# A depthwise convolution that accumulates in PSUM instead of SBUF, and small products that move to spare columns

**Profile.** The page is one execution under the profiler, slowest core; times in us unless marked ns, Lnnn a source line. Parts: engine busy times, 40 slices in busy tenths (PEclk is TensorE's granted clock), DMA queues, the critical chain, the costliest instruction groups (busy, mean ns, idle before and its releaser), DMA issues.

```text
span 2964.3 us, 37748 instructions
## 1 busy us (share of the span) xinstructions
PE 2556.6 (86%) x14370; PEld 2403.5 (81%) x14370; DVE 1416.6 (48%) x2149; ACT 536.7 (18%) x680; POOL 1438.2 (49%) x593
## 2 busy tenths in 40 slices
PE   7799799996646469987677999999779999999998
PEld 7689769996646469976544579999779999999997
DVE  1521289999999970089656721221262221221212
ACT  2223551110000001241134520000120011001101
POOL 3432204446887874658012335655564455444542
PEclk6899899997868779989569999999989999999999
DMA  6122201132212124321220025653101111111112
GB/s 250 39 55 67 82 3 48 43 94 72 73 51 64 58 69 119 101 93 43 78 75 22 11 82 188 225 161 133 42 15 50 43 35 46 50 46 35 42 46 79
DMA packets 258050, 217.08 MB, mean 73 GB/s; under 512 B 10529, under 2 KB 236931, under 8 KB 257725
## 3 DMA queue, kind: packets, MB, share of 16 engines
q1 hardware_dynamic: 222164, 127.29, 14.8%
q10 hardware_dynamic: 35817, 88.84, 9.1%
HBM read 163.90 MB, written 52.20 MB: 73 GB/s over the span
## 4 chain that ended last, share of the span: by engine, by line
PE 67%; DVE 12%; POOL 11%; issue 5%; DMA 2%; ACT 2%; SPq 0%; DVEq 0%; ACTq 0%; POOLq 0%
PE acc L1566 57%; POOL whi L519 10%; PE acc L1841 2%; DVE mx L1428 1%; PE acc L1534 1%; DVE score L1200 1%; DVE st L1109 1%; DMA raw<-in_w_in_dram 1%; PE acc L1792 1%; PE acc L1578 1%; PE aux L1587 1%; PE acc L1816 1%; POOL wlo L522 1%; PE acc L1787 1%; DVE probs L1424 1%
## 5 line engine op out<-in xcount | busy, mean ns | idle before, releaser
L1566 PE MATMUL acc<-xa,whi 128*128 128x364 f32 x4176 | 1054.9, 334 | 196.9 <-POOL wlo L522 185.6
L519 POOL TENSOR_TENSOR whi<-raw,one 128x1024 fp32r<-128x1024 f32 (+2 forms) x201 | 604.3, 3006 | 806.7 <-PE acc L1566 801.9
L1566 PEld LDWEIGHTS acc<-xa,whi 128*128 128x128 f32 x4176 | 754.2, 192 | 199.9 <-POOL wlo L522 186.3
L1566 PE MATMUL acc<-xa,wlo 128*128 128x364 f32 x2088 | 694.5, 333 | 0.0
L1566 PE MATMUL acc<-xb,whi 128*128 128x364 f32 x2160 | 535.9, 329 | 3.4 <-POOL wlo L522 3.4
L522 POOL TENSOR_TENSOR wlo<-raw,whi 128x1024 fp32r<-128x1024 f32 (+2 forms) x201 | 435.0, 2164 | 15.7
L1566 PEld LDWEIGHTS acc<-xa,wlo 128*128 128x128 f32 x2088 | 400.1, 192 | 0.0
L1566 PE MATMUL acc<-xf,whi 128*128 128x364 f32 x1536 | 382.1, 330 | 6.3 <-issue 6.3
L1566 PEld LDWEIGHTS acc<-xb,whi 128*128 128x128 f32 x2160 | 384.0, 189 | 3.8 <-POOL wlo L522 3.8
L1566 PE MATMUL acc<-xb,wlo 128*128 128x364 f32 x1080 | 355.3, 329 | 0.0
L1274 DVE SCALAR_TENSOR_TENSOR st<-apad,wdwT,st 128x559 f32<-128x559 f32 x480 | 342.3, 789 | 0.0
(11 more groups left out here) (251 smaller groups left out, 2618.5 us busy)
## 6 DMA issues: line engine op xcount, KB each, us to landing
raw<-in_w_in_dram SPq DMA_DIRECT2D x72, 512.0 KB, 3.8
wmod<-in_w_ada_dram SPq DMA_DIRECT2D x32, 512.0 KB, 4.7
raw<-in_w_dram SPq DMA_DIRECT2D x32, 512.0 KB, 4.1
raw<-in_w_dram SPq DMA_DIRECT2D x64, 256.0 KB, 2.8
gate_d<-st ACTq DMA_DIRECT2D x24, 546.0 KB, 3.6
st<-gate_d ACTq DMA_DIRECT2D x24, 546.0 KB, 4.9
m_d<-st ACTq DMA_DIRECT2D x16, 546.0 KB, 3.6
st<-m_d ACTq DMA_DIRECT2D x16, 546.0 KB, 5.6
```

Of the source, the lines that this page charges most:

```text
L519: nc.gpsimd.tensor_tensor(whi[:, s, 0:k, 0:m], part, one[:, 0:1].unsqueeze(2).broadcast_to([P, k, m]), ALU.mult).then_inc(w_hi, 1)
L1566: last = nc.tensor.matmul(acc[0:m, s, c, 0:CW], w[:, s, k, 0:m], x[:, half, k, CW * c:CW * (c + 1)], start=(k == 0 and p == 0), stop=(k == ...
```

**Timings so far.**

- median of 3 runs: 2963.36 us (2963.22 to 2965.72)
- span of the profiled execution: 2964.3 us
- TensorE matmul busy: 2556.6 us, 86%
- VectorE busy: 1416.6 us, 48%
- GpSimd busy: 1438.2 us, 49%
- ScalarE busy: 536.7 us, 18%
- DMA: 217.08 MB, mean 73 GB/s
- mean granted TensorE clock: 0.908 of full speed

**Task.**

```python
mod = jax.nn.silu(c) @ W['w_ada'] + W['b_ada']              # adaLN, for c_prompt and c_sample
sh1, sc1, g1, sh2, sc2, g2 = jnp.split(mod[:, None, :], 6, axis=-1)
h = rms_norm(x, W['g_norm1']) * (1 + sc1) + sh1
a_in, b_in, q, k, v, qi, ki, wi, gl = split_cols(h @ W['w_in'])
a = a_in[..., :D_CONV] * jax.nn.sigmoid(a_in[..., D_CONV:])
hist = zeros(B, CONV_W - 1, D_CONV) if cache is None else cache[3]
apad = jnp.concatenate([hist, a], axis=1)
new_conv = apad[:, -(CONV_W - 1):]
a = causal_dwconv(apad, W['w_dw'], W['b_dw'])               # 31 taps, 1024 channels
y_a = jax.nn.silu(layer_norm(a, W['ln_c_g'], W['ln_c_b'])) @ W['w_pa']
gates = jax.nn.sigmoid(gl)                                  # 3 x 1024 columns of the projection
u = jax.nn.gelu(b_in)[..., :D_GMLP]
```

**Modification.**

1. The prompt's part of a row (1024 columns) accumulates in PSUM: half h in the bank `aux[:, h, :]`, 512 columns each. The tap order and the waits are as before. The column range between prompt and sample is no longer computed.
2. The sample's part (64 columns) is made in two halves of 32 columns: one TENSOR_TENSOR multiplies a view of 32 x 31 (32 windows of 31 neighbours, shifted by one each) with the broadcast taps, and one reduction sums each group of 31. The bias is added when the sums are copied into the row. Semaphore `conv_sm` orders these.
3. The row goes back with one copy out of PSUM, one TENSOR_SCALAR of 4 columns and one of 64.
4. The loop over rows is unrolled in the program.
5. Since `aux` is taken, `modulate` writes to columns 400 and 401 of the first bank of the tile's own `acc` set (the tile uses 364 columns of that bank), and it runs ahead of the tile's `gemm` instead of behind it. ScalarE copies the two columns to SBUF (`mod_raw`) ahead of each evacuation: 32 small instructions. VectorE's `modulation` reads `mod_raw` and waits for the last evacuation instead of the last `modulate`. TensorE no longer waits for `hist_ok`.

```diff
@@ ScalarE, gates (the same for u, with 6 * KT + 2 * j and GELU)
                     wait(act, gate_st[j], 16 * i)
+                    nc.scalar.activation(mod_raw[:, bass.ds(4 * i + 2 * j, 2)],
+                                         acc[:, (N_GATE + j) % 2, 0, MODC:MODC + 2], ACT.Copy)
                     nc.scalar.activation(chunks(stage(j)), product((N_GATE + j) % 2), ACT.Sigmoid).then_inc(ev_act, 1)
@@ VectorE
-            with dve.Fori(0, KT) as i:
...
+            TAPS = list(range(2, CONV_W)) + [0]
+            SAMPLE = CONV_N - DEC
+            for i in range(KT):
+                row, tap = apad[:, i, :], wdwT[:, i, :]
+                bias = par[:, R_BDW + i:R_BDW + i + 1]
+                sums, terms = st[:, 4, 0:DEC], st[:, 4, DEC:DEC + DEC // 2 * CONV_W].rearrange("p (n w) -> p n w", w=CONV_W)
+                def sample_terms(half):
+                    first = row[:, SAMPLE + DEC // 2 * half:SAMPLE + DEC // 2 * half + 1]
+                    windows = bass.AP(first.tensor, first.offset, [list(first.ap[0]), [1, DEC // 2], [1, CONV_W]])
+                    nc.vector.tensor_tensor(terms, windows, tap.unsqueeze(1).broadcast_to([P, DEC // 2, CONV_W]),
+                                            ALU.mult).then_inc(conv_sm, 1)
+                def sample_sums(half):
+                    dve.wait_ge(conv_sm, 4 * i + 2 * half + 1)
+                    nc.vector.reduce_sum(sums[:, DEC // 2 * half:DEC // 2 * (half + 1)], terms, AX_X).then_inc(conv_sm, 1)
...
-                for a, b in halves:
-                    nc.vector.tensor_scalar(conv[:, a:b], row[:, 1 + a:1 + b], tap[:, 1:2], par[:, bass.ds(i + R_BDW, 1)],
+                for half in range(2):
+                    nc.vector.tensor_scalar(aux[:, half, :], row[:, 1 + 512 * half:513 + 512 * half], tap[:, 1:2], bias,
                                             ALU.mult, ALU.add).then_inc(conv_ch, 1)
-                        nc.vector.scalar_tensor_tensor(conv[:, a:b], row[:, w + a:w + b], tap[:, w:w + 1], conv[:, a:b],
+                for m, w in enumerate(TAPS):
+                    if m in (0, 4):
+                        wait(dve, conv_sm, 4 * i + m // 2)
+                        sample_terms(m // 4)
+                    if m in (2, 6):
+                        sample_sums(m // 4)
+                    for half in range(2):
+                        dve.wait_ge(conv_ch, 2 * CONV_W * i + (2 * m + half + 1))
+                        nc.vector.scalar_tensor_tensor(aux[:, half, :], row[:, w + 512 * half:w + 512 * half + 512],
+                                                       tap[:, w:w + 1], aux[:, half, :], ALU.mult, ALU.add).then_inc(conv_ch, 1)
                 dve.wait_ge(conv_ch, 2 * CONV_W * i + 2 * CONV_W)
-                nc.vector.tensor_scalar(row[:, 0:SEQ], conv[:, 0:SEQ], 1.0, None, ALU.mult)
-                nc.vector.tensor_scalar(row[:, TOK:NT], conv[:, 0:NT - TOK], 0.0, None, ALU.mult)
-                nc.vector.tensor_copy(row[:, SEQ:TOK], conv[:, CONV_N - DEC:CONV_N]).then_inc(conv_ok, 1)
+                nc.vector.tensor_copy(row[:, 0:SEQ].rearrange("p (b n) -> p b n", b=2), aux[:, :, :])
+                dve.wait_ge(conv_sm, 4 * (i + 1))
+                nc.vector.tensor_scalar(row[:, TOK:NT], sums[:, 0:NT - TOK], 0.0, None, ALU.mult)
+                nc.vector.tensor_scalar(row[:, SEQ:TOK], sums, bias, None, ALU.add).then_inc(conv_ok, 1)
-            dve.wait_ge(ada_mm, ADA1 + MODS - MOD1)
-            modulation(aux[:, 0, 0:2 * (MODS - MOD1)], MOD1, MODS, 4, gain2, M_SC2, R_GN2)
+            dve.wait_ge(ev_act, N_VG)
+            modulation(mod_raw[:, :], MOD1, MODS, 4, gain2, M_SC2, R_GN2)
@@ TensorE
-                    last = nc.tensor.matmul(aux[:, 0, bass.ds(4 * i + 2 * j, 2)], wmod[j][:, k, :], cT[:, :, k],
+                    last = nc.tensor.matmul(acc[:, (N_GATE + j) % 2, 0, MODC:MODC + 2], wmod[j][:, k, :], cT[:, :, k],
                                             start=(k == 0), stop=(k == KT - 1))
-            pe.wait_ge(hist_ok, 1)
                     pe.wait_ge(ev_act, 2 * i + (N_GATE + j - 1))
+                    modulate(i, j)
                     gemm(2 * i + (N_GATE + j), (N_GATE + j) % 2, xa)
-                    modulate(i, j)
```

More of the change, by code:

```diff
@@ L219, in hybrid_stream_step @@
         ri = put("ri", [P, H])
+        mod_raw = put("mod_raw", [P, 2 * (MODS - MOD1)])
+        MODC = 400
         assert at[0] <= nc.sbuf_usable_end, at[0]
@@ L264, in hybrid_stream_step @@
         hist_ld, hist_tr, hist_ok = sem("hist_ld"), sem("hist_tr"), sem("hist_ok")
-        conv_ch, conv_ok = sem("conv_ch"), sem("conv_ok")
+        conv_ch, conv_sm, conv_ok = sem("conv_ch"), sem("conv_sm"), sem("conv_ok")
         gate_st = [sem("gate_st0"), sem("gate_st1")]
@@ L809, in _ @@
                     act.wait_ge(gate_st[0], 32 * i + (16 * j + 16 * 3 * KT // 2))
+                    nc.scalar.activation(mod_raw[:, bass.ds(4 * i + (6 * KT + 2 * j), 2)],
+                                         acc[:, (N_U + j) % 2, 0, MODC:MODC + 2], ACT.Copy)
                     nc.scalar.activation(chunks(stage(0)), product((N_U + j) % 2), ACT.Gelu_apprx_tanh).then_inc(ev_act, 1)
@@ L1265, in _ @@
                 for m, a in enumerate((SEQ, APW - HIST)):
-                    nc.vector.tensor_scalar(ctail[:, bass.ds(i, 1), m:m + 1, :].rearrange("p a b n -> p (a b n)"),
-                                            row[:, a:a + HIST], 1.0, None, ALU.mult)
-                for a, b in halves:
-                    nc.vector.tensor_scalar(conv[:, a:b], row[:, 1 + a:1 + b], tap[:, 1:2], par[:, bass.ds(i + R_BDW, 1)],
+                    nc.vector.tensor_scalar(ctail[:, i, m, :], row[:, a:a + HIST], 1.0, None, ALU.mult)
@@ L1270, in _ @@
+                for half in range(2):
+                    nc.vector.tensor_scalar(aux[:, half, :], row[:, 1 + 512 * half:513 + 512 * half], tap[:, 1:2], bias,
                                             ALU.mult, ALU.add).then_inc(conv_ch, 1)
-                for m, w in enumerate(list(range(2, CONV_W)) + [0]):
-                    for c, (a, b) in enumerate(halves):
-                        dve.wait_ge(conv_ch, 2 * CONV_W * i + (2 * m + c + 1))
-                        nc.vector.scalar_tensor_tensor(conv[:, a:b], row[:, w + a:w + b], tap[:, w:w + 1], conv[:, a:b],
-                                                       ALU.mult, ALU.add).then_inc(conv_ch, 1)
+                for m, w in enumerate(TAPS):
[8 more added lines that the diff above has]
+                                                       tap[:, w:w + 1], aux[:, half, :], ALU.mult, ALU.add).then_inc(conv_ch, 1)
```

**Forecast.** It took TensorE's 186 us of waits for GpSimd's split as the bound during the convolution. Means at 1082.1 instead of 1267.38 us save 185.3: 2964.3 becomes 2779.0 on the profile, 2778 us as median; range 2762 to 2805 (0.68).

**Effect.** Run time went down by 6.7%.

| | before | changed |
|---|---|---|
| median | 2964.54 us (2963.22 to 2966.08, 4 runs) | 2768.65 us (2761.51 to 2774.43, 4 runs) |
| span of the profiled execution | 2964.3 us | 2769.2 us |
| mean granted TensorE clock | 0.908 | 0.938 |

The changed kernel takes 0.9329 of the time before (95% interval 0.9308 to 0.9350), 195.9 us less by the medians and 195.1 us less by the spans. The forecast was 2778 us, 9.4 us above the median.

What follows compares the result with a forecast made beforehand.

Steps and rivals of the forecast that it cites:

- The split: GpSimd's line 519 in the convolution: held 34.8 to 38.8 us by VectorE's two-input SBUF reads, TensorE idle 186 us meanwhile.
- To the end of the run: Convolution: a back-to-back run of VectorE instructions reading two SBUF tensors, 60 in 42.8 us, shuts GpSimd out until it ends.
- TensorE's side, 202 us: Tiles during the convolution: 186 us of idle time and some 16 of slow clock go; last tile ends at 1057.6.
- VectorE's row, 49.6 us: One convolution row on VectorE takes 49.6 us, before 52.4; eight rows end the convolution at 1074.4.
- row without meetings: One convolution row on VectorE without waits for GpSimd: its terms sum to 48.0 us.
- meetings with GpSimd, per row: VectorE's waits where products, tails and short instructions meet GpSimd: 1.6 us per row, least 0, most 9.6.
- From the last row to the means, 7.7 us: Behind the convolution, the same steps as before take 7.7 us, so the LayerNorm means start at 1082.1.
- The moved products: Modulate ahead of its gemm: no added matmuls, weights in time, ScalarE's copies (0 to 3.7 us each) hidden.
- The fixed cost per access to PSUM: Rival 1, convolution: STT loses its overlap and takes 742 ns, 37 us more over 480, total 2815 us; chance 0.15.
- The remaining lock: Rival 2, convolution: any STT still shuts GpSimd out; 2941 us with two tiles per row, some 2830 with three; chance 0.10.
- Two passes of the bank: Rival 3, convolution: in-place accumulation needs two passes, rows take 81.6 us, total 3034; chance 0.05.
- The quicker VectorE: Rival 4, convolution: rows of 47.7 us or less, TensorE sets the end, total 2763; chance included in the forecast's 0.68.

**Why the prediction was right, step by step.**

**The split was what TensorE waited for, and the cause was two reads from SBUF: right, and shown.** Line 521 has a median of 1.89 us and a maximum of 2.48, the chain goes through it no more, the clock is 1.00. The runs with two reads and one read, each with the write on the other side, separate the reads from the write. "To the end of the run" was too simple. With two reads a run of 48 STT can also let GpSimd in (74.7 us for the last row of the kernel with the sum in SBUF), and a hole of 0.15 us ends the hold-up. My inference held only for runs issued without a hole in which GpSimd arrives late. The rule by the number of inputs was also too narrow: in the earlier trace rows the copy of line 1277 has one input and takes 2.27 us beside a split, and 0.69 us in the kernel with a fill behind each fifth tap, where it meets none. A copy within SBUF contends too. The prediction used this (its short instructions "can still meet GpSimd") without saying so in its rule.

**TensorE's side, 202 us: right, to the tenth by luck.** Its last tile was forecast for 1057.6 us, and ScalarE takes it at 1057.60. In the repeated run it is 1058.20, and 1060.22 in the kernel without the sample part, where the stage began 2.6 us later. Both parts are there: matmul busy time up to the means fell from 459.8 to 443.5 us, 16.3 of slow clock, and the idle 186 us are gone (busy for all of the 384.4 us from 673.00 to 1057.40).

**VectorE's row, 49.6 us: measured 48.65**, (1067.5 - 678.3) / 8. Term by term:

| term | forecast | measured |
|---|---|---|
| STT duration | 742 ns | 746 ns |
| STT, start to start | 665 ns | 31.62 / 48 = 659 ns |
| pair of first taps | 1.3 us | 1.43 us |
| a product | 1.11 us | 1.09 us when alone |
| copy out of PSUM | 1.22 us | 1.22 us |
| tails, 4 and 64 columns, waits at the end of the row | 1.15 us | 0.53 us |
| row without meetings | 48.0 us | 47.1 us |
| meetings with GpSimd, per row | 1.6 us | 1.5 us |

The meetings are what instructions took beyond their time alone: line 1274 28.1 us for its 16, where 16 x 1.18 would be 18.9, line 1285 2.1 us once and line 1303 1.1 us once, 12.3 us in eight rows. The row without meetings is the mean row less that. The unknown price, writing to PSUM and accumulating in place, came out where the read side had pointed. Eight rows make 389.2 us instead of 396.8, and the convolution, which began 0.7 us late, ends at 1067.5 instead of 1074.4. Most of the whole miss is here, and nearly all of that is the row without meetings (8 x 0.9 = 7 us): the STT's period (480 x 6 ns = 2.9 us) and the short instructions with the waits at the row's end (8 x 0.6 = 5 us), of which 0.7 us per row had been put in from no row; the first taps took 1 us more. The estimate of the meetings was right.

**From the last row to the means, 7.7 us: measured 6.5, by another path.** Before, these 7.7 us went through VectorE's gains (lines 1083 and 1286, 2.41 and 2.45 us beside a split on GpSimd) and the transposes behind them. Now the gains (lines 1089 and 1311) take 0.24 us each, since no split is running at that moment, and the path is ScalarE's square of the last row and the two additions on GpSimd, 1.12 + 2.26 + 2.49 us and the waits between. That is timing and not a saving: in the kernel without the sample part the gains fall beside a split again (lines 1089 and 1307, 2.35 and 2.45 us in the chain). I had carried the old sum over without asking which of its steps would still be the last, and beside what they would run.

**The moved products cost nothing: right**, by the run with them alone. ScalarE's copies take 172 ns. The feared table loads, two of 1.28 us, come at four of the eight tiles of u and at none of the gates'; both are hidden, since ScalarE had been idle for 10.7 us ahead of the first. The unrolled program adds no time that the profile shows.

**The sum.** The means came 8.1 us earlier than forecast, and the rest of the kernel is 1.7 us shorter, so the span is 2769.2 where the sum gave 2779.0.

**The rivals.** The fixed cost per access to PSUM fell: 659 ns from start to start leaves no room for another 65 or 77. The Trainium skill ("VectorE: DVE Perf Modes", section on the trn2 errata) has 62 cycles more for PSUM, 65 ns; its figure is for an input in PSUM, and with the second input there the median STT takes 740 ns against 740 with both in SBUF (written to SBUF), and 746 against 747 (written to PSUM), so the measurement decides against it here. The remaining lock fell with line 521; as a kernel of its own (sum in SBUF) it gives 2893 us, between its two cases of 2830 and 2941. Two passes of the bank fell with the duration. The quicker VectorE was half true: it was quicker, but still 10 us behind TensorE, and the kernel without the sample part, where TensorE does set the end, is at 2765.84, 3 us over that rival's 2763.

**What to carry to other kernels.**

When an engine's instruction takes many times its own duration, ask which instruction of another engine it ends with, and compare a stage where the same instruction is not held up: operands tell more than busy shares. Where VectorE runs long two-input instructions beside GpSimd, keep one of the two large inputs in PSUM; a hole in its run restores turns, but each turn is then paid for (2885 to 2890 us, against 2769 without sharing). And once the starved engine runs freely, the stage is worth only what the next limit leaves: a forecast needs both ends worked out, here 1057.6 and 1067.5 us.

**What the runs showed of the hardware that was not expected.**

- A hold-up by turns or by the run: STT with two reads from SBUF, issued every 663 to 713 ns and so overlapping (they take 740 to 790), kept GpSimd out for 24 to 39 us, over some 36 to 54 instructions. A one-column fill of 60 ns or a hole of 0.15 to 0.18 us ended it. The Trainium skill ("SBUF — State Buffer", section "SBUF: two separate sides") has the shared port pair as an exclusive lock, held for the whole instruction by whichever of the two engines starts first. The same page's rule (section "Who interferes with whom") that a VectorE instruction with two inputs from SBUF contends with a GpSimd instruction that reads SBUF, and one with a single such input outside the two-port modes (which a copy or a TENSOR_SCALAR can enter) does not, agrees with the STT here: the split takes 1.89 us beside one read, up to 38.8 beside two. But one instruction's hold does not give 29 us. In the kernel with the sum in SBUF GpSimd was shut out when it came at 703.15 us, 4.4 us into an unbroken run; in the last run it came at 1115.14, 2.3 us into the run, and from then on never more than about 3 us behind its own last turn, and got in each time. The limit is not a clean one: in the kernel with two reads and the write in PSUM GpSimd was shut out 3.9 us into a run, and in the one with a fill behind each fifth tap it came 2.8 us into a run (742.30 us) and waited 4.2 us, to the next fill. What sets it is open.
- Waiting for the instruction directly ahead costs VectorE its overlap and more: 0.97 us from start to start instead of 0.71 at 559 columns, 1.39 us at 1024 columns for instructions of 1.29.
- VectorE accumulates in place in a PSUM bank at nearly the pace of SBUF: 746 ns for 512 columns, 480 times within 20 ns, against 740 in SBUF.
- Copies within SBUF wait for GpSimd although they have one input. The 1024 columns of a row take 0.69 us alone (kernel with the sum in SBUF, at 1187.65 us) and 2.27 us beside a split; out of PSUM they take 1.22 us every time, 8 of 8.
